# A router, sixteen experts and their scatter: expert 0 opened group by group, one scatter of whole rows for each expert

## The diff under test

- Right after the eight rounds on the latents, the row numbers of groups 0 and 1 are turned, and these two groups are gathered, each under its own wait. The steps of tile 4 (residual, low part, logits, softmax) come behind the eight rounds, in between the steps of expert 0's groups; its scaling by `rsy` is done by ScalarE.
- TensorE opens expert 0 with group 0 alone over the 8 slots of part 0, then group 1, then group 0 over two slots of part 1. Between them stand the transposes of tile 4's affinities and of the tables. Group 2 of part 0 follows. The slots are released with group 2.
- The loads of ring slots 12 to 17 wait for other events.
- Each expert's 80 rows are put together whole in `yr` (64 latents, 16 context tokens, 1024 wide) by four ScalarE copies and two VectorE additions, and scattered by one indirect DMA. The end reads half rows as before.

```diff
+        yr = at("yr", E0 + 4096, [P, D])
+        yb = at("yb", E0 + 43008, [P, 512])
...
-                if n == 12:
-                    sp.wait_ge(router_gone, 1)
                 if n == 14:
                     sp.wait_ge(x2_stored[1], 16 * (NT // 2))
                 if n == 15:
                     sp.wait_ge(y_used, NT)
                 if n == 16:
-                    sp.wait_ge(tab_set, 1)
                     sp.wait_ge(x2_stored[0], 16 * ((NT + 1) // 2))
+                    sp.wait_ge(lg_done, NT)
+                if n == 17:
+                    sp.wait_ge(tabT_done, 3)
...
+            def gather(g, done):
+                rows = xn_dram[0:4 * LAT, :] if g < 2 else xn_dram[:, :]
+                pool.indirect_dma_start(xe[:, g, :], None, rows,
+                                        bass.IndirectOffsetOnAxis(ap=idx_g[g][:, :], axis=0)).then_inc(done, 16)
+
             for i, t in enumerate(LATE):
                 pool.wait_ge(y_sq, i + 1)
                 rstd(rsy[:, i:i + 1], ssy[:, i:i + 1], D, EPS).then_inc(y_rs, 1)
+                if t == NL:
+                    for x in range(2):
+                        pool.wait_ge(x2_stored[x], 32)
+                    for g in range(2):
+                        pool.wait_ge(idxg_set, g + 1)
+                        gather(g, (first_gathered, gathered)[g])
...
             pool.wait_ge(x2_stored[0], 16 * ((NT + 1) // 2))
-            pool.wait_ge(x2_stored[1], 16 * (NT // 2))
+            pool.wait_ge(idxg_set, 3)
+            gather(2, gathered)
             pool.wait_ge(idx_ready, 1)
 
-            def gather():
-                for g in range(3):
-                    pool.indirect_dma_start(xe[:, g, :], None, xn_dram[:, :],
-                                            bass.IndirectOffsetOnAxis(ap=idx_g[g][:, :], axis=0)).then_inc(gathered, 16)
-
-
             def scatter():
-                for idx, rows in ((idx_sA[:, :], yrA[:, :]), (idx_sB[0][:, :], yrB[0:CC, :]),
-                                  (idx_sB[1][:, :], yrB[32:32 + CC, :])):
-                    pool.indirect_dma_start(ysum_dram[:, :], bass.IndirectOffsetOnAxis(ap=idx, axis=0), rows, None,
-                                            compute_op=ALU.add).then_inc(scattered, 16)
+                pool.indirect_dma_start(ysum_dram[:, :], bass.IndirectOffsetOnAxis(ap=idx_r[:, :], axis=0), yr[0:CT, :], None,
+                                        compute_op=ALU.add).then_inc(scattered, 16)
...
+                pool.tensor_copy(idx_r[:, :], idxR[:, bass.ds(e, 1)]).then_inc(idxs_set, 1)
+                pool.wait_ge(idxs_set, e + 1)
...
+            pe.wait_ge(affT_used, 1)
+            pe.wait_ge(tab_ready, 1)
+            rows_T(7, 0)
+            rows_T(7, 1).then_inc(tabT_done, 1)
             x1_T_(NT - 1)
             router(NT - 1)
-            aff_T(NT - 1)
-            pe.wait_ge(tab_ready, 1)
-            for g in range(3):
-                last = pe.transpose(ps[:, 5, g * E_:(g + 1) * E_], fG[:, g, :, :].rearrange("e x j -> e (x j)"),
-                                    par[0:E_, 0:E_])
-            last.then_inc(tabT_done, 1)
-            pe.transpose(ps[0:2 * KD, 4, 0:P], GG2[:, :, :].rearrange("p c k -> p (c k)"), ident)
-            pe.wait_ge(tab_ready, 2)
-            pe.transpose(ps[:, 6, 0:E_], fA[:, :], par[0:E_, 0:E_])
-            for n in range(2):
-                pe.transpose(ps[0:CC, 6, (4 + n) * E_:(5 + n) * E_], fB[:, n, :], par[0:E_, 0:E_])
-            pe.transpose(ps[:, 6, 2 * E_:3 * E_], vA[:, :], par[0:E_, 0:E_])
-            pe.transpose(ps[0:64, 6, 3 * E_:4 * E_], vB[:, :], par[0:E_, 0:E_]).then_inc(tabT_done, 1)
-            pe.wait_ge(tab_set, 1)
...
+            def first_part(G, ks, groups):
+
+                n = 2 * GW[G]
+                for k in ks:
+                    w = arrived(("gu", 0, G, k))
+                    for g in groups:
+                        for x in range(4):
+                            last = mm(ps[32 * x:32 * x + 32, group_bank(G) + g, 0:n], xeT[:, k, 32 * g:32 * g + 32],
+                                      w[:, x * n:(x + 1) * n], k == 0, k == KD - 1)
+                    if 2 in groups:
+                        last.then_inc(w_used, 1)
+
+            def first_gate_up():
+
+                pe.wait_ge(x_add, 1)
+                first_part(0, range(3), (0,))
+                aff_T(NT - 1)
+                first_part(0, range(3, 7), (0,))
+                pe.wait_ge(tab_ready, 2)
+                rows_T(3, 2).then_inc(tabT_done, 1)
+                first_part(0, range(7, KD), (0,))
+                pe.wait_ge(x_add, 2)
+                first_part(0, range(4), (1,))
+                tables_T()
+                first_part(0, range(4, KD), (1,))
+                first_part(1, range(2), (0,))
+                pe.wait_ge(x_add, 3)
+                first_part(0, range(KD), (2,))
+                for k in range(KD):
+                    first_part(1, (k,), (1, 2) if k < 2 else (0, 1, 2))
+                pe.wait_ge(tab_set, 1)
...
+                if is_first(e):
+                    first_gate_up()
+                else:
+                    gate_up(e, 0)
+                    gate_up(e, 1)
...
+            act.wait_ge(y_rs, NT)
+            act.activation(row[0][:, :], ps[:, 0:2, :].rearrange("p b n -> p (b n)"), ACT.Copy,
+                           scale=rsy[:, 4:5]).then_inc(y_scaled, 1)
...
-                act.wait_ge(scattered, val(e, 48, 16 * NT))
-                act.activation(yrA[:, :], ps[:, 3, :], ACT.Copy, scale=gA[:, bass.ds(number(e), 1)]).then_inc(yr_ready, 1)
-                act.activation(yrB[0:64, :], ps[0:64, 4, :], ACT.Copy,
-                               scale=gB[:, bass.ds(number(e), 1)]).then_inc(yb_low, 1)
+                act.wait_ge(scattered, val(e, 16, 16 * NT))
+                for n in range(2):
+                    last = act.activation(yr[0:CL, 512 * n:512 * n + 512], ps[CL * n:CL * n + CL, 3, :], ACT.Copy,
+                                          scale=gA[CL * n:CL * n + CL, bass.ds(number(e), 1)])
+                last.then_inc(yr_ready, 1)
+                for n in range(2):
+                    last = act.activation(yr[CL:CT, 512 * n:512 * n + 512], ps[32 * n:32 * n + CC, 4, :], ACT.Copy,
+                                          scale=gB[32 * n:32 * n + CC, bass.ds(number(e), 1)])
+                last.then_inc(yb_low, 1)
...
             for r in range(CL // 8):
                 choose(work, LAT, 0, r, r < CL // 8 - 1)
-                if r == 3:
-                    residual(NT - 1)
-                if r == 4:
-                    h2_low(NT - 1)
-                if r == 5:
-                    l_max(NT - 1)
-                if r == 6:
-                    affinity(NT - 1)
+            dve.wait_ge(y_done, NT)
+            for x in range(4):
+                last = dve.tensor_scalar(fG[:, 0:2, x, :], topi[:, 0:CL].rearrange("e (g j) -> e g j", g=2), 4.0, float(x),
+                                         ALU.mult, ALU.add)
+            link(last)
+            dve.sem_inc(tab_ready, 1)
+            dve.wait_ge(tabT_done, 1)
+            for g in range(2):
+                dve.tensor_copy(idx_g[g][:, :], ps[:, 7, g * E_:g * E_ + 1]).then_inc(idxg_set, 1)
+
+            dve.wait_ge(y_scaled, 1)
+            dve.wait_ge(ld_x[NL], 32)
+            dve.tensor_tensor(row[0][:, :], row[0][:, :], ggrow[:, 1, :], ALU.mult).then_inc(y_used, 1)
+            dve.wait_ge(y_used, NT)
+            dve.tensor_tensor(x1[:, home(NL), :], x1[:, home(NL), :], row[0][:, :], ALU.add).then_inc(x1_ready, 1)
+            dve.tensor_copy(idxT[:, 0:2, :], ps[:, 7, 0:2 * E_].rearrange("p (g e) -> p g e", g=2))
+            h2_low(NT - 1)
+
+            def scaled(c, g0, g1):
+                src = xs[:, g0:g1, :].rearrange("p g (f j) -> p f g j", f=KD)
+                dst = xeT[:, :, 32 * g0:32 * g1].rearrange("p f (g j) -> p f g j", j=32)
+                gain_ = A2[:, c, :].unsqueeze(2).unsqueeze(3).to_broadcast([P, KD, g1 - g0, 32])
+                dve.tensor_tensor(dst, src, gain_, ALU.mult).then_inc(x_mul, 1)
+
+            def shifted(c, g0, g1):
+                dst = xeT[:, :, 32 * g0:32 * g1]
+                shift = modT[:, SH2:SH2 + KD, c:c + 1].to_broadcast([P, KD, 32 * (g1 - g0)])
+                dve.tensor_tensor(dst, dst, shift, ALU.add).then_inc(x_add, 1)
+
+            def first_tokens(g):
+                c = g // 2
+                src, dst = xe[:, g, :], xs[:, g, :]
+                dve.transpose(dst, src).then_inc(xs_ready if c else first_turned, 1)
+                dve.wait_ge(*((xs_ready, 1) if c else (first_turned, g + 1)))
+                scaled(c, g, g + 1)
+                dve.wait_ge(x_mul, g + 1)
+                shifted(c, g, g + 1)
+
+            dve.wait_ge(first_gathered, 16)
+            first_tokens(0)
+            l_max(NT - 1)
+            dve.wait_ge(gathered, 16)
+            first_tokens(1)
+            affinity(NT - 1)
...
+            dve.wait_ge(tabT_done, 3)
...
```

(126 more changed lines are left out.)

39 lines of the change are left out of this document (16 added, 23 removed).

## The computation

```python
def expert_choice_ffn(h, w_router, w_gate, w_up, w_down):
    xt = h.reshape(T, D)                                   # D = 1024
    aff = softmax(xt @ w_router)                           # 16 experts
    cap = 2 * T // 16                                      # 64 latents, 16 context tokens
    g, idx = lax.top_k(aff.T, cap)
    xe = xt[idx]
    hid = silu(xe @ w_gate) * (xe @ w_up)                  # D_FF = 2816
    ye = (hid @ w_down) * g[..., None]
    out = zeros_like(xt).at[idx.reshape(-1)].add(ye.reshape(-1, D))
# in layer():  h = rmsnorm(x, g_pre_ffn) * (1 + sc2) + sh2
#              y = expert_choice_ffn(h, ...);  x = x + gt2 * rmsnorm(y, g_post_ffn)
```

## The kernel as it stood

| | us |
|---|---|
| median of 3 runs (lowest, highest) | 1983.23 (1981.74, 1986.6) |
| the profiled execution: its time, its span | 1982.1, 1980.3 |
| PE busy | 1912.2 (97%) |
| DVE busy | 447.8 (23%) |
| PE idle before L1177, L1231, L1196, L1236 (waits for DVE) | 5.3, 4.3, 3.2, 1.3 |
| PE idle before L871 put down to "issue" (4 times, longest 7.8) | 10.8 |

### Its profile

One profiled execution on the slowest core, in us unless ns is written; L12 is line 12 of the kernel. 1 busy time (PEld: TensorE's weight loads), 2 busy tenths in 40 slices (PEclk: granted clock), 3 DMA queues, 4 the chain that ended last, 5 costly groups with the idle time before them and its releaser, 6 DMA issues.

```text
span 1980.3 us, 36678 instructions
## 1 busy us (share of the span) xinstructions
PE 1912.2 (97%) x16640; PEld 916.5 (46%) x16640; DVE 447.8 (23%) x788; ACT 274.9 (14%) x511; POOL 187.4 (9%) x277
## 2 busy tenths in 40 slices
PE   6999999999959999999999999999999999999995
PEld 3889787779843333333333333333333333333333
DVE  2442255557361101101010111101101010110104
ACT  3222244444210000000000000000000000000001
POOL 2000000000110101010010100101010010100003
PEclk9999999999979999999999999999999999999998
DMA  9751111112559999999999999999999999999993
GB/s 385 280 207 62 46 49 54 43 54 86 202 220 412 416 417 412 420 412 418 414 411 420 412 419 413 417 415 412 420 411 415 413 412 420 411 413 411 420 401 147
DMA packets 103844, 644.51 MB, mean 325 GB/s; under 512 B 12224, under 2 KB 15696, under 8 KB 46096
## 3 DMA queue, kind: packets, MB, share of 16 engines
q1 hardware_dynamic: 95408, 621.37, 76.7%
q0 software_dynamic: 8288, 20.86, 3.5%
HBM read 625.66 MB, written 16.52 MB: 324 GB/s over the span
## 4 chain that ended last, share of the span: by engine, by line
PE 94%; DMA 2%; DVE 2%; issue 1%; ACT 0%; SPq 0%; POOL 0%; POOLq 0%; DVEq 0%; ACTq 0%
PE ps L871 92%; DMA slab_x<-in_w_mod_blocks 1%; DMA gg_c<-gg_dram 1%; PE ps L1040 1%; PE ps L1177 0%; PE ps L959 0%; DVE fin L2095 0%; DVE Gs L1782 0%; PE ps L904 0%; PE ps L1070 0%; DVE row L1922 0%; DVE x L1925 0%; POOL out L860 0%; DVE topi L1950 0%; SPq L591 0%
## 5 line engine op out<-in xcount | busy, mean ns | idle before, releaser
L871 PE MATMUL ps<-ring,xeT 128*32 128x512 f32 (+1 forms) x9216 | 916.4, 557 | 9.0 <-issue 9.0
L871 PEld LDWEIGHTS ps<-ring,xeT 128*32 128x32 f32 x9216 | 314.2, 110 | 607.9 <-issue 606.2
L871 PE MATMUL ps<-ring,hidT 128*32 128x512 f32 x4224 | 459.8, 592 | 0.0
L871 PEld LDWEIGHTS ps<-ring,hidT 128*32 128x32 f32 x4224 | 148.5, 110 | 301.5 <-issue 300.5
L2051 DVE TENSOR_TENSOR hid<-sil,ps 128x768 f32<-128x768 f32 (+1 forms) x48 | 42.6, 888 | 990.4 <-ACT sil L1599 990.4
L1599 ACT ACTIVATE sil<-ps 128x768 f32<-128x768 f32 (+1 forms) x48 | 36.3, 757 | 1006.8 <-PE ps L871 1006.8
L807 POOL COPY idx_g<-idxT 128x1 int32 x42 | 13.7, 367 | 878.8 <-DVE xs L2028 878.8
L871 PE MATMUL ps<-hT_hi,gq_hi 128*128 128x320 f32 x256 | 88.2, 344 | 0.0
L871 PE MATMUL ps<-in_hi,hT_hi 128*128 128x384 f32 x240 | 82.2, 343 | 0.0
L871 PE MATMUL ps<-in_lo,hT_hi 128*128 128x384 f32 x240 | 80.3, 335 | 0.0
L871 PE MATMUL ps<-in_hi,hT_lo 128*128 128x384 f32 x240 | 80.3, 335 | 0.0
(11 more groups left out here) (246 smaller groups left out, 1428.3 us busy)
## 6 DMA issues: line engine op xcount, KB each, us to landing
ring<-in_w_gu SPq DMA_DIRECT2D x256, 1024.0 KB
ring<-in_w_dn SPq DMA_DIRECT2D x176, 1024.0 KB
ring<-in_w_gu_rest SPq DMA_DIRECT2D x128, 768.0 KB
slab_y<-in_w_mod_blocks SPq DMA_DIRECT2D x8, 2048.0 KB, 8.3
in_slab<-in_w_in_blocks SPq DMA_DIRECT2D x6, 1536.0 KB, 9.0
gq<-in_w_gates SPq DMA_DIRECT2D x16, 512.0 KB, 3.3
slab<-in_w_mod_blocks SPq DMA_DIRECT2D x3, 2048.0 KB, 15.8
x<-in_x_sample SPq DMA_DIRECT2D x8, 512.0 KB, 4.4
```

The lines of the kernel that those rows point to most:

```text
L871: return pe.matmul(out, lhsT, rhs, start=first, stop=last, **kw)
```

## Timing with the edit

About level: a run takes 0.23% less time than it did.

The changed kernel takes 1979.68 us (median of 14 runs, 1977.11 to 1981.83) where the kernel before takes 1984.76 us (median of 14 runs, 1981.23 to 1986.77). The ratio is 0.9977, with a 95% interval of 0.9970 to 0.9985: 4.6 us less (0.0023 x 1984.76), against the 7.5 us forecast. The profiled execution took 1979.66 us, its span is 1977.9 us. In its trace the mixer's last matmul ended 1.2 us later than in the trace before (568.0 against 566.8 us), so starts are best compared from there.

What follows compares the result with a forecast made beforehand. The prediction took TensorE to bound the kernel behind the router. From 1983.2 us it took 8.9 off for expert 0's earlier start and added 1.4 for the weights' smaller gain: 1975.7 us, 8 in 10 between 1971.5 and 1980.5.

Steps and rivals of the forecast that it cites:

- the 7.5 us forecast: Whole kernel: the time was to fall from 1983.2 us to 1975.7 us.
- the range: Whole kernel: a time between 1971.5 and 1980.5 us, given 8 chances in 10.
- The start of expert 0: Behind the router, which was to end last at 587.2 us: expert 0 starts near 587.5 instead of 596.4, 8.9 us earlier.
- 6.1 us had been taken: Before expert 0: the gather of group 0 lands 6.1 us later; its transpose, scale and shift end near 586 us.
- TensorE is the limit, so an earlier start moves all the experts forward: From 596.4 us, through the experts: TensorE is busy nearly without a gap, so expert 0's 8.9 us should carry through.
- The give-back of 1.4 us: Experts to finish: slots held for group 2, nearly full DMA engines and possibly late sums take back about 1.4 us.
- may relieve this queue slightly: DMA queue before the finish: the single scatter may shorten it slightly, with no size given; its four ScalarE copies have room.
- the 0.70 for "faster by over 0.3%": Whole kernel: chance 0.70 of being faster by over 0.3%, against 0.24 within 0.3% and 0.06 slower by over 0.3%.

## Looking back

### Why the time stayed in the range while the sum behind it was wrong

**Main cause.** The kernel is 4.6 us faster (ratio 0.9977) through its new scatter, one of 80 whole rows an expert: with the scatter alone the kernel took 1979.87 us (0.9979), with the new opening alone 1982.61 us (1.0000). The opening starts TensorE's experts 8.0 us earlier, but the DMA engines are full of expert weights, and the sums for the finish queue behind them, so it gave nothing at the end. The scatter's gain has more than one part. The close of the program, behind the last store, is 2.1 us shorter with it in all four traces that have it (8.8 us against 11.0). The weight stream gains 1 to 2.5 us: with the new opening the sums arrive 1.0 us earlier, with the old opening the 3.1 us that TensorE had lost in the last expert are gone and expert 0 to the last SiLU takes 2.5 us less, and the DMA engines' share for scatters and gathers falls by 0.2% of 1180 us. The remainder is not accounted for; the pace of the finish, which differed by up to 2.1 us between traces, is as large.

**The start of expert 0: right in size, wrong in what comes last.** The prediction put it 8.9 us earlier, held by the router. Measured from the mixer's end it is 8.0 us earlier. The gather of group 0 came last: GpSimd issued it 1.2 us after the row numbers were there (579.33 to 580.53 us), and it landed in 7.5 us beside full weight loads where 6.1 us had been taken. The router itself ended where it had been put, at 588.4 us, 587.2 when the mixer's later end is taken off.

**"TensorE is the limit, so an earlier start moves all the experts forward": it moved TensorE and not the end.** TensorE runs an expert every 85.0 us in every trace, and its last matmul ended at 1953.5 instead of 1961.3 us, although expert 0 had become 2.1 us longer: the kernel before had lost 3.1 us in its last expert. But the sums read back, queued behind the weights, let the finish start at 1942.75 us where TensorE would have let it start at about 1936 us; with the new opening and the old scatter the same wait was 7.69 us.

**The give-back of 1.4 us is the step that failed.** The prediction named the right mechanism, slots held for group 2, full DMA engines, a late landing of the sums, and sized it at 1.4 us. With the opening alone the whole 8 us were given back. That kernel's trace shows where, against the kernel before: 7.8 us more between the last SiLU and the first square, almost all of it the wait for the sums; expert 0 longer by 1.9 us, which had no term in the sum; the finish longer by 1.8 us; and against these the 3.1 us that the kernel before had lost in its last expert. The trace before had hinted at it: 23.1 us for a 512 KB read that takes 6.3 us in the same kernel when its loads are lighter, and a DMA share of 1.02 through all experts. A busy TensorE was taken for the only limit where two limits lay side by side. With 2 of 34.6 MB an expert taken off the weight loads, the old opening ran at 0.9979 and the new one at 0.9939 (both with the old scatter): the opening is worth 7.9 us (about 5 to 11) as soon as the stream has room.

**The scatter was given next to nothing ("may relieve this queue slightly") and was the whole gain.** For the queue alone "slightly" was not far off, 1 to 2.5 us; the 2.1 us of the close had no term in the sum. With lighter loads the old scatter was not slower than the new one (0.9939 against 0.9951, intervals that overlap). That does not make the stream its only cost: in those two traces the shorter close (8.82 against 10.97 us) is offset by a longer finish (27.6 against 25.5 us). That the four copies on ScalarE have room was right: they stand in no wait of TensorE's, which ran every expert in the same 85.0 us. Cutting the new scatter from 80 to 16 rows gave about 7 us more (0.9941). By the shares of the DMA engines (an estimate: 1.5% of 1180 us for 3.55 MB, against 97.9% for 478.67 MB) a megabyte of it takes 5.0 us and a megabyte of weights 2.4 us. The Trainium skill, DMA: Bandwidth & Descriptors, section "Issuing engines are not separate DMA queues", says that transfers started by GpSimd and by SyncE run on the same 16 DMA engines and interleave. By that rule the trace agrees: with 16 rows the share of GpSimd's queue fell from 3.0% to 1.5% and that of the weights rose from 97.9% to 99.2%.

**The two misses offset each other in part.** The forecast was -8.9 + 1.4; measured is 0.0 for the opening (-8.0 at its start, all of it given back) and -4.2 to -4.6 for the scatter. That leaves 4.6 of the 7.5 us forecast. So the time fell inside 1971.5 to 1980.5 us by luck, for another reason than the one given, and the 0.70 for "faster by over 0.3%" leaned on the hidden term: the gain is 0.23% (0.15 to 0.30%).

**What stays open.** Why the close of the program, in which SyncE waits for TensorE's queue, takes 5.6 us with the one scatter and 7.8 us with the three, the profile does not show; the new scatter also changes the instructions of GpSimd, ScalarE and VectorE around it. Nor does it show what sets the pace of the finish: VectorE waited there for GpSimd four times, twice or never, and as the new opening with the old scatter had four such waits too, the scatter's form alone does not decide it. So the medians' difference of 4.2 to 4.6 us between the scatters is in part unexplained. Half rows and the number of DMAs were not told apart, and no run took the bytes away and left the rows. In the one profiled execution of the kernel before, TensorE lost 3.1 us in the last expert; whether that is the usual form of the loss is not known either.

### What to carry to other kernels

Where both TensorE and the DMA engines stand at 9 from end to end, price a change on each of the two paths, and look at the time from issue to landing: if it grows along the kernel, the stream sets the end and a better opening is worth nothing until bytes, or other transfers, are taken off it. A load issued behind such a stream (here the sums for the finish) arrives when the stream allows. Scatters with an add belong in that account at a price of their own: here 64 rows of 4 KB an expert, 3.9 MB in all, cost about 7 us, and by the engines' shares a megabyte cost twice what a megabyte of weights does, while halving the number of rows at the same bytes saved little. When two kernels are compared, look at every stretch of the trace to the end of the span, the close behind the last store too, before a difference of a few microseconds is put down to one cause. A comparison that comes out even can be two differences that cancel.

### What the runs showed of the hardware that was not expected

- One core sustained 415 GB/s for 1300 us, with stretches of 420, and no more came out when TensorE asked earlier. The Trainium skill, DMA: Bandwidth & Descriptors, section "Bandwidth", has 425 GB/s for a 16 MB load of a single core; by that figure the stream ran within 3% of such a load, and this trace agrees with its 415.
- The close of the program, a wait of SyncE for TensorE's queue behind the last store, took 7.8 us in the four traces with the old scatter (three indirect DMAs an expert) and 5.6 us in the four with the new one, full or lighter loads, 80 rows or 16.
- The three scatters of one expert, whose issue began at 686.39 us in the trace before, were followed by a dip from over 420 to 346 GB/s at a DMA share of 1.05; the engines were full and moved less. The single scatter, issued at 683.92 us in the trace after, has nearly the same dip, in one window instead of two (the last row):

```profile
688.00:692.00 4.00, 4.00 (x44) 1.30 (x40) 0.00 (x0) 0.00 (x0) 2.70 (x3) 1.00 1.03 405
692.00:696.00 4.00, 4.00 (x44) 1.28 (x40) 0.00 (x0) 0.00 (x0) 0.00 (x0) 1.00 1.05 346
```
```profile
688.00:692.00 4.00, 4.00 (x44) 1.22 (x40) 0.00 (x0) 0.00 (x0) 0.00 (x0) 1.00 1.05 343
```

- GpSimd's power of 128 numbers, 0.58 us where VectorE is idle, takes 1.53 us beside VectorE's and ScalarE's finish. Where it comes late VectorE waits 0.44 us a tile. With four such waits (the change with lighter loads) the stretch from the first square to the last store took 27.6 us, with none (the new opening with the old scatter and lighter loads) 25.5 us. The rows are of the kernel after:

```profile
1944.26 0.58 POOL L733 TENSOR_TENSOR rsx<-rsx,mhalf 128x1 f32<-128x1 f32 x1
...
1946.35 1.53 POOL L733 TENSOR_TENSOR rsx<-rsx,mhalf 128x1 f32<-128x1 f32 x1
```
